# Eight-core decoder layer: a second queue for x, VectorE's eviction of x, halved transposes, 1 MB pieces

**Profile.** The page is one execution under the profiler, slowest core; times in us unless marked ns, Lnnn a source line. Parts: engine busy times, 40 slices in busy tenths (PEclk is TensorE's granted clock), DMA queues, the critical chain, the costliest instruction groups (busy, mean ns, idle before and its releaser), DMA issues.

```text
span 233.4 us, 3854 instructions; the slowest of 8 cores (226.4 to 233.4 us)
## 1 busy us (share of the span) xinstructions
PE 147.4 (63%) x1466; PEld 103.4 (44%) x1466; DVE 127.8 (55%) x407; ACT 53.3 (23%) x125; POOL 52.3 (22%) x70
## 2 busy tenths in 40 slices
PE   8899999999997999979888200005406050605045
PEld 8678898987764568656553100002102020202022
DVE  0351577997984137861209844897444343444461
ACT  2252716144342466562011000200000000000000
POOL 5000000557001000140004773006505142230000
PEclk9999999999999799995898755556655555565557
DMA  6999999999999999999922999999999999999990
GB/s 135 266 326 315 341 320 306 280 277 257 303 248 275 335 273 294 204 350 268 298 81 46 337 302 277 321 350 348 323 354 334 347 334 345 345 336 350 329 383 25
DMA packets 13842, 67.31 MB, mean 288 GB/s; under 512 B 1536, under 2 KB 2176, under 8 KB 9472
## 3 DMA queue, kind: packets, MB, share of 16 engines
q1 hardware_dynamic: 8928, 33.51, 48.2%
q0 software_dynamic: 4896, 33.56, 42.4%
HBM read 66.93 MB, written 0.13 MB: 287 GB/s over the span
## 4 chain that ended last, share of the span: by engine, by line
DMA 69%; PE 9%; issue 8%; DVE 7%; SPq 3%; POOL 2%; ACT 1%
DMA W<-in_uv,E 23%; DMA W<-in_wq 12%; DMA W<-in_gk 11%; DMA W<-in_w 7%; DMA W<-in_wout 7%; DMA W<-in_own 6%; PE PS L952 4%; PE PS L926 3%; DMA W<-in_gq 3%; DVE E L1582 2%; POOL W L589 2%; SPq L450 1%; DVE E L1231 1%; ACT E L1077 1%; DVE E L1568 0%
## 5 line engine op out<-in xcount | busy, mean ns | idle before, releaser
L952 PE MATMUL PS<-W,E 128*32 128x256 f32 x256 | 26.7, 593 | 74.2 <-DVE E L1568 74.2
L1582 DVE SCALAR_TENSOR_TENSOR E<-W,PS 128x1024 f32<-128x1024 f32 x32 | 38.5, 1220 | 36.4 <-DMA W<-in_uv,E 36.4
L952 PEld LDWEIGHTS PS<-W,E 128*32 128x32 f32 x256 | 10.9, 160 | 89.9 <-DVE E L1568 51.8
L589 POOL DMA_INDIRECT W<-in_uv,E x30 | 28.3, 945 | 44.5 <-PE PS L952 34.4
L1124 ACT ACTIVATE E<-E 128x4 f32<-128x4 f32 (+1 forms) x9 | 1.8, 205 | 76.1 <-DVE E L1582 76.1
L511 POOL TENSOR_TENSOR E<-E,MHALF 128x1 f32<-128x1 f32 (+4 forms) x8 | 6.6, 822 | 51.6 <-DVE E L1467 14.2
L690 PE MATMUL PS<-E,W 128*128 128x256 f32 x64 | 15.0, 386 | 0.5 <-ACT E L1077 0.5
L695 PE MATMUL PS<-W,E 128*128 128x256 f32 x64 | 14.9, 383 | 0.2 <-DVE E L1418 0.2
L648 PE MATMUL PS<-E,W 128*128 128x256 f32 x64 | 14.4, 381 | 0.0
L1077 ACT ACTIVATE E<-PS 128x256 f32<-128x256 f32 (+5 forms) x25 | 9.2, 384 | 22.9 <-PE PS L926 9.6
L695 PEld LDWEIGHTS PS<-W,E 128*128 128x128 f32 x64 | 11.9, 190 | 2.2 <-DVE E L1418 0.6
(11 more groups left out here) (275 smaller groups left out, 244.5 us busy)
## 6 DMA issues: line engine op xcount, KB each, us to landing
W<-in_wq SPq DMA_DIRECT2D x16, 512.0 KB, 7.4
W<-in_own SPq DMA_DIRECT2D x8, 524.0 KB, 7.2
W<-in_w SPq DMA_DIRECT2D x8, 512.0 KB, 7.8
W<-in_wout SPq DMA_DIRECT2D x8, 512.0 KB, 7.8
W<-in_gk SPq DMA_DIRECT2D x3, 1024.0 KB, 17.0
W<-in_kv SPq DMA_DIRECT2D x1, 2048.0 KB, 22.2
W<-in_gq SPq DMA_DIRECT2D x4, 512.0 KB, 7.4
W<-in_xkv SPq DMA_DIRECT2D x3, 520.0 KB, 10.0
```

Of the source, the lines that this page charges most:

```text
L589: g.indirect_dma_start(pair(n), None, dram["uv"], bass.IndirectOffsetOnAxis(EROW[:, n:n + 1], 0)).then_inc(row_in[n % RING], 16)
L952: last = mm(b[rows(j), 0:YW], COEFZ[:, n], ring(n, 1)[:, j * YW:(j + 1) * YW], start=n == 0, stop=n == ALL - 1)
L1582: v.scalar_tensor_tensor(four(JUNK[n % 2]), four(ring(n, 0)), 1.0, PS[:, k:k + JJ, 0:YW], ALU.mult, ALU.mult, accum_out=DOTS[:, n:n + 1]). ...
```

**Timings so far.**

| what | value |
|---|---|
| median of 3 runs | 234.51 us (234.18 to 235.08) |
| the profiled execution | 235.62 us, span 233.4 us on its slowest core (core 4) |
| spans of the 8 cores | 226.4 to 233.4 us |
| busy: PE, DVE, ACT, POOL | 147.4, 127.8, 53.3, 52.3 us |
| PE busy from 20 to 35 us and from 42 to 60 us | 15.00 of 15, 17.77 of 18 us |
| DMA from 42 to 60, 80 to 100, 100 to 116.4 us | 260, 270, 300 GB/s |
| DMA from 116.7 to 128.4 us | share 0.21 |
| DMA from 160 to 200 us | share 0.99, 341 GB/s |
| a piece of wq, issue to landing | 7.4 us |
| issue of the last 8 pieces of wq | from 100.71 us, over 13.17 us |
| first and last gather of whole pairs issued | 124.4 and 193.2 us |

**Reference program.**

```python
h = _rmsnorm(x, attn_norm[l]); proj = h @ w_in[l]
o_a = _nsa(q_a, kc, vc, ks_, vs_, kw, vw, gate_a, ...)      # compressed, selected, windowed attention
o_b = _gdn(qkv_b, z_b, a_b, b_b, ...)                        # gated DeltaNet, chunked
x = x + jnp.concatenate([o_a, o_b], axis=-1) @ w_out[l]      # x1
# _peer(_rmsnorm(x1)): per head the top 16 of 128 x 128 product keys
qry = hf @ w_query
...
act = jax.nn.gelu(jnp.einsum('td,thkd->thk', xb, u_tab[eb]))
coef = gb * act
out = jnp.einsum('thk,thkd->td', coef, v_tab[eb])            # x1 + out is the result
```

**Patch.** SyncE issues the first and third transfer of `XKV_STEPS`, ScalarE the second and fourth on its own queue. The job `x` (evict to SBUF) goes from ScalarE to VectorE and ahead of `vtok 1`; the orders around it are changed; `o` takes its compressed part last. `y 1` is added to X in two halves and `h2t` becomes two jobs. The pieces are 1 MB, two under way, and the coefficients are made for two gathers at a time, right behind their dot products.

```diff
-    ("r1",), ("s", 2), ("s", 3), ("r1t",), ("kvv", 1), ("sc",), ("vtok", 0), ("vtok", 1), ("x",), ("pt", 0), ("xt",), ("pt", 1),
-    ("r0",), ("pt", 2), ("r0t",), ("pct",), ("pt", 3), ("og",), ("o",), ("ot",), ("y", 0), ("y", 1), ("h2t",)] + routed
+    ("r1",), ("s", 2), ("s", 3), ("r1t",), ("kvv", 1), ("sc",), ("vtok", 0), ("x",), ("vtok", 1), ("pt", 0), ("xt",), ("pt", 1),
+    ("r0",), ("pt", 2), ("r0t",), ("pt", 3), ("og",), ("pct",), ("o",), ("ot",), ("y", 0), ("y", 1), ("h2t", 0), ("h2t", 1)] + routed
 ... (vector)
-    ("kqt",), ... ("s", 2), ("s", 3), ("sc",), ("rr", 1), ("vtok", 1), ("xt",), ("pcs",), ...
+    ("kqt",), ... ("s", 2), ("s", 3), ("sc",), ("x",), ("rr", 1), ("xt",), ("vtok", 1), ("pcs",), ...
 ... (scalar)
-    ("s", 2), ("s", 3), ("kvv", 1), ("sc",), ("vtok", 0), ("x",), ("pt", 0), ("pt", 1), ("r0",),
-    ("pt", 2), ("r0t",), ("pct",), ("pt", 3), ("o",), ("ot",), ("h2t",)] + routed
+    ("s", 2), ("kvv", 1), ("s", 3), ("sc",), ("vtok", 0), ("pt", 0), ("r0",),
+    ("pt", 1), ("r0t",), ("pt", 2), ("pt", 3), ("pct",), ("o",), ("ot",), ("h2t",)] + routed
...
-AHEAD = 4
+AHEAD = 2
-for name, n in (("gk3", 2), ("own", 8), ("w1_0", 4), ("w1_1", 4), ("gq", 4), ("wout", 8),
-                ("wq0_0", 4), ("wq0_1", 4), ("wq1_0", 4), ("wq1_1", 4)):
+for name, n in (("gk3", 1), ("own", 4), ("w1_0", 2), ("w1_1", 2), ("gq", 2), ("wout", 4),
+                ("wq0_0", 2), ("wq0_1", 2), ("wq1_0", 2), ("wq1_1", 2)):
-CHUNKS = [(i, i + 4) for i in range(0, ALL - 4, 4)] + [(ALL - 4, SPLIT), (SPLIT, ALL)]
+CHUNKS = [(i, i + 2) for i in range(0, ALL, 2)]
...
 # sync
-            for i, (cols, _) in enumerate(XKV_STEPS):
+            for i in (0, 2):
+                cols = XKV_STEPS[i][0]
                 sp.dma_start(XKV[:, cols], dram["xkv"][:, cols]).then_inc(xkv_in[i], 16)
 # scalar
+            for i in (1, 3):
+                cols = XKV_STEPS[i][0]
+                act.dma_start(XKV[:, cols], dram["xkv"][:, cols]).then_inc(xkv_in[i], 16)
...
 # tensor, "o"
-                    evacuated(pe, "pct")
-                    evacuated(pe, "c2v")
-                    mm(b[:, 0:P], VBD[0:32].rearrange("p g d -> p (g d)"), PCT[0:32, :], start=True, stop=False)
 ... (the 16 products with VSW, then)
+                    evacuated(pe, "pct")
+                    evacuated(pe, "c2v")
+                    for g in range(GROUPS):
+                        d = slice(g * DH, (g + 1) * DH)
+                        last = mm(b[d, 0:P], VBD[0:32, g], PCT[0:32, :], start=False, stop=True)
 # tensor, "h2t"
-                    warm(b, 2)
-                    evacuated(pe, "y", 1)
-                    transposes(b, [X[:, f * P:(f + 1) * P] for f in range(2)])
+                    if T == 0:
+                        warm(b, 2)
+                    pe.wait_ge(s["x1_half"], 1)
+                    if T == 1:
+                        evacuated(pe, "y", 1)
+                    transposes(b, [X[:, T * P:(T + 1) * P]])
 # tensor, "q": the chunks with f = 0 first, behind ("h2t", 0), then those with f = 1, behind ("h2t", 1)
 # vector, "y 1"
-                    release(v.tensor_tensor(X, X, b[:, 0:YW], ALU.add), *job)
+                    v.tensor_tensor(X[:, 0:P], X[:, 0:P], b[:, 0:P], ALU.add).then_inc(s["x1_half"], 1)
+                    release(v.tensor_tensor(X[:, P:YW], X[:, P:YW], b[:, P:YW], ALU.add), *job)
 # vector, after each dot product
-                if n > CHUNKS[made][1] or n == CHUNKS[made][1] and n >= SPLIT:
+                if n + 1 == CHUNKS[made][1]:
                     coefficients(made)
                     made += 1
-            for c in range(made, len(CHUNKS)):
-                coefficients(c)
```

More of the change, by code:

```diff
@@ L164, in orders @@
         ("ownr",), ("w32", 4), ("p32", 4), ("c2k",), ("c2v",), ("p5",), ("kcr",), ("gqt", 0), ("gqt", 1), ("vb", 3), ("p6",),
[1 row of a table removed]
-        ("vtok", 1), ("xt",), ("pcs",), ("og",), ("norm",), ("y", 0), ("y", 1), ("h2t",)] + routed
[1 row of a table added]
+        ("vtok", 1), ("pcs",), ("og",), ("norm",), ("y", 0), ("y", 1), ("h2t", 0), ("h2t", 1)] + routed
     scalar = lead + [
@@ L169, in orders @@
         ("own",), ("inverse", 3), ("h1",), ("kt", 0), ("kt", 1), ("h1t",), ("w5",), ("inverse", 4), ("gq",), ("p5",), ("qt",), ("w6",), ("gqt", 1), ("kc",), ("kq",), ("vb", 3),
-        ("s", 0), ("s", 1), ("r1t",), ("s", 2), ("s", 3), ("kvv", 1), ("sc",), ("vtok", 0), ("x",), ("pt", 0), ("pt", 1), ("r0",),
-        ("pt", 2), ("r0t",), ("pct",), ("pt", 3), ("o",), ("ot",), ("h2t",)] + routed
+        ("s", 0), ("s", 1), ("r1t",), ("s", 2), ("kvv", 1), ("s", 3), ("sc",), ("vtok", 0), ("pt", 0), ("r0",),
+        ("pt", 1), ("r0t",), ("pt", 2), ("pt", 3), ("pct",), ("o",), ("ot",), ("h2t",)] + routed
     gpsimd = [("kx", 0), ("kx", 1), ("kk", 1), ("rot", 0), ("rot", 1), ("own",), ("c2k",), ("gqt", 1), ("lq",), ("rr", 0), ("kvv", 1), ("rr", 1), ("og",), ("ss",)]
@@ L390, in build @@
                  "egs_ready bg_ready eg_ready darg_ready dexp_ready conv_ready silu_ready norms_ready l2_ready "
-                 "ti_init acb_ready inv_zero ti_diag tt_diag tt_off qconv_ready qsilu_ready sqq_ready nq_ready qd_ready nr1_ready rr_ready ends_ready xk_gain xk_mean "
+                 "ti_init acb_ready inv_zero ti_diag tt_diag tt_off qconv_ready qsilu_ready sqq_ready nq_ready qd_ready nr1_ready rr_ready x1_half ends_ready xk_gain xk_mean "
                  "xk_rstd kr_ready xq_mean xq_gain xq_rstd xr_ready gate_exp y_ready kc_mean kc_rstd kcr_ready scm_ready "
@@ L897, in run @@
                         for k in range(NT):
-                            last = mm(b[g * DH:(g + 1) * DH, 0:P], VSW[:, k, 2 * br + g], PT[u][:, k], start=False,
-                                      stop=br == 1 and k == NT - 1)
+                            mm(b[g * DH:(g + 1) * DH, 0:P], VSW[:, k, 2 * br + g], PT[u][:, k], start=br == 0 and k == 0, stop=False)
+                    evacuated(pe, "pct")
[3 more added lines that the diff above has]
+                        last = mm(b[d, 0:P], VBD[0:32, g], PCT[0:32, :], start=False, stop=True)
                     end(last)
@@ L916, in run @@
                 elif kind == "h2t":
-                    warm(b, 2)
-                    evacuated(pe, "y", 1)
-                    transposes(b, [X[:, f * P:(f + 1) * P] for f in range(2)])
+                    if T == 0:
[4 more added lines that the diff above has]
+                    transposes(b, [X[:, T * P:(T + 1) * P]])
                 elif kind == "q":
-                    evacuated(pe, "h2t")
                     for i in range(2):
                         landed(pe, f"wq{T}_{i}")
[L924 to L927, removed]
+                    for f in range(2):
+                        evacuated(pe, "h2t", f)
+                        for c in range(f, DC, 2):
+                            for j in range(JJ):
+                                last = mm(b[rows(j), 0:256], H2T[:, f, (c // 2) * OWN:(c // 2 + 1) * OWN],
+                                          WQ[T][j // 2][:, c, j % 2], start=c == 0, stop=c == DC - 1)
                     end(last)
@@ L1055, in run @@
                     A(SQQ, QC, ACT.Square).then_inc(s["sqq_ready"], 1)
-                elif kind in ("kc", "w5", "w6", "kq", "x", "r0", "r0t", "kvct", "pt", "kt", "qt", "pct", "o", "ot", "qyt", "q", "gq", "h1"):
+                elif kind in ("kc", "w5", "w6", "kq", "r0", "r0t", "kvct", "pt", "kt", "qt", "pct", "o", "ot", "qyt", "q", "gq", "h1"):
                     full(act, *job)
@@ L1064, in run @@
                         "w6": lambda: (W6[0:HALF], b[0:HALF, :].rearrange("p (n c) -> p n c", c=HALF)),
-                        "kq": lambda: (TURN[kind], b[:, 0:P]), "x": lambda: (TURN[kind], b[:, 0:P]), "r0": lambda: (TURN[kind], b[:, 0:P]),
+                        "kq": lambda: (TURN[kind], b[:, 0:P]), "r0": lambda: (TURN[kind], b[:, 0:P]),
                         "r0t": lambda: (RT0, b[:, 0:GH * OWN].rearrange("p (h t) -> p h t", h=GH)),
@@ L1085, in run @@
                 elif kind == "h2t":
+                    act.wait_ge(s["x1_half"], 1)
                     evacuated(act, "y", 1)
@@ L1394, in run @@
                                             b[HALF:P, :].rearrange("p (n c) -> p n c", c=HALF), -1.0, None, ALU.mult), *job)
-                elif kind == "r1":
+                elif kind in ("r1", "x"):
                     full(dve, *job)
-                    release(v.tensor_copy(TURN["r1"], b[:, 0:P]), *job)
+                    release(v.tensor_copy(TURN[kind], b[:, 0:P]), *job)
                 elif kind == "r1t":
@@ L1525, in run @@
                     dve.wait_ge(load_in["x"], 16)
-                    release(v.tensor_tensor(X, X, b[:, 0:YW], ALU.add), *job)
-                    evacuated(dve, *job)
+                    if T == 0:
+                        release(v.tensor_tensor(X, X, b[:, 0:YW], ALU.add), *job)
+                        evacuated(dve, *job)
+                        return
```

(10 more changed lines are left out.)

**Estimate beforehand.** Compute was taken to bound the kernel until about 122 us, DMA engines filled by gathers from about 128 to 226 us. Gains of 0.6, 1.0, 0.5 and 0.3 us, 2.4 less some 0.2, gave 232.3 us, range 230.6 to 234.4.

**Outcome.** New time over old: 0.9884, so faster.

| | before | after |
|---|---|---|
| median | 234.34 us of 4 runs (233.59 to 235.08) | 231.55 us of 4 runs (231.02 to 232.37) |
| ratio | 1 | 0.9884, 95% interval 0.984 to 0.9928 |
| profiled execution, span of its slowest core | 235.62 us, 233.4 us (core 4) | 231.69 us, 229.9 us (core 6) |
| spans of the 8 cores | 226.4 to 233.4 us | 226.0 to 229.9 us |

What follows compares the result with a forecast made beforehand.

Steps and rivals of the forecast that it cites:

- The frame: Whole kernel: compute bounds it until about 122 us, then gathers at some 340 GB/s; earlier routing moves the whole gather phase.
- Start: Loading of x, four issues taking 2.3 us on one queue: two queues save part of the issue time, 0.6 us.
- Order and halves: DeltaNet's tail to first query product: x on VectorE saves about 1.0 us, halved transposes overlapping add and eviction 0.5 us.
- The 1 MB pieces: Weight loads: same bytes under way, wq0 has about 8 us to spare, so nothing counted.
- The strongest way to slower: Weight loads: queue runs dry, wq0 over 10 us later, TensorE waits; about 236.5 us; slower by over 0.5%: 0.09.
- End: After the last gathers: 16 matmuls remain instead of 64, but last coefficients come about 0.3 us later; gain 0.3 us.
- small instructions: Whole kernel: the additional small instructions cost some 0.2 us, taken off the summed gains.

**Why the prediction was right in its sum, and wrong in its terms.**

The measured 231.55 us lie 0.8 us below the forecast of 232.3, inside the range from 230.6 to 234.4; that the sum came out so near was luck, as the terms below show. The main cause of the gain is the stretch from the attention scores to the first query product: 20.3 us before, 16.9 us after, on the mean of 8 cores. With only the new orders, the eviction of x by VectorE and the halved transposes this stretch took 17.2 us, and the kernel 231.26 us against 235.42 us (a ratio of 0.9829). All stretches in this section are means of the 8 cores of one profile for each kernel.

**The frame.** It said that TensorE's chain sets the start of the routing, and that the gather phase moves with it at the rate of the DMA engines. That held: from the first query product to the last add both kernels need 114.2 us, although the last gather of a whole pair was issued at 180.0 us instead of 193.2, on the slowest core of each. The DMA engines gave 341 GB/s from 160 to 200 us in both.

**Start, forecast -0.6 us, measured +2.2: the step that failed.** The prediction said of the four transfers that bring x and the first weights: "Two queues save part of that issue time, but the bytes still share the engines." The second half of that sentence was what mattered. The issue time was saved (1.6 us for 3.0), yet the first transfer could be used at 7.9 us instead of 5.9, on the mean, as the first two now arrive within a microsecond of each other. TensorE can start with one alone, so it starts later. The Trainium skill says in "DMA: Bandwidth & Descriptors", under "Queues, rings and completion order", that each DMA engine goes round the queues that have work, a packet at a time; the near-joint arrival agrees with that. TensorE then idled 1.3 to 3.7 us behind its warm-up products, and on four cores the clock fell to 1.2 GHz for 3.4 to 6.8 us. The products with the weights `gk` began at 18.7 instead of 16.5 us. With the transfers put back on one queue, all else as after, they began at 16.5 us again. This undid SyncE's earlier issue of the weights (1.63 us for 3.07) as well; which of the two delays the first transfer was not taken apart.

**Order and halves, forecast -1.5 us, measured -3.4.** The mechanism was the forecast one: x was stuck behind four evictions of ScalarE, and TensorE idled 1.24 us for it. By the kernel before with three filler products in that wait, which took the clock's fall away and left the order as it was, 1.4 us of the 3.4 are the clock (20.3 to 18.9 us). The order is 1.4 us (18.9 to 17.5, in a kernel with the new orders and whole transposes), where 1.0 was forecast, the halves 0.4 us (17.54 to 17.17), where 0.5 was forecast, and 0.2 us more came with the rest of the change. All three kernels that have the 1 MB pieces and the new orders need 16.9 us, with one queue or two and with coefficients for two gathers or four, so these 0.2 us probably belong to the pieces. The clock was the missing term. It stood in the page of the kernel before, whose slices are 5.8 us long:

```profile
PE   8899999999997999979888200005406050605045
PEclk9999999999999799995898755556655555565557
```

"PEclk" has a 5 from 105 to 111 us and an 8 behind it on the slowest core, with PE at 9 and 8 tenths, and the granted 0.79 of 100 to 116.4 us was left unpriced. A core with that fall needed 21.2 to 21.3 us here (20.0 with a short one), a core without it 19.0 to 19.1.

The Trainium skill says in "TensorE: Matmul & The Clock Gate", under "What's actually happening", that TensorE's clock is throttled by default and that activity releases it. The runs agree, and show how little idleness was enough here: with the 1.24 us wait among small products, 7 of 16 cores in two kernels fell; with the wait filled or gone, none of 48 cores in six kernels. The length of the wait alone does not decide it: at the start of the two kernels with two queues four cores that idled 3.2 to 3.7 us kept the full clock, and nine that idled 2.0 to 2.9 us fell, out of ten such cores.

**The 1 MB pieces, forecast 0.** "I count nothing for them" also failed: with the pieces alone the kernel took 233.71 us against 235.42 (0.9934), and the way from the products with the weights `own` to the attention scores took 29.6 us instead of 30.5. The query weights had time to spare, as the prediction said: with the pieces alone the first half of them landed 6.6 to 13.1 us ahead of the first query product. The gain came elsewhere. Timeline of the kernel before, core 4:

```profile
71.49 0.53 PE L759 MATMUL PS<-E 64*64 64x32 f32 x11
...
73.43 0.78 PE L759 MATMUL PS<-E 64*64 64x32 f32 x21 [1.41 <-issue]
```

and of the kernel after, core 6:

```profile
74.73 1.12 PE L760 MATMUL PS<-E 64*64 64x32 f32 x32
```

TensorE stops within one job of 32 like products, none of which reads loaded data; the stop is put down to "issue", and is not a wait for a piece. With 512 KB pieces seven of 8 cores of the kernel before show such a stop of 0.6 to 1.8 us between 70 and 82 us; in the kernel after three have one, of at most 0.8 us. A packet of 16 KB of the instruction queue starts at 71.1 us on core 4, and in the kernel before each of the stops begins 0.8 to 1.9 us behind the start of such a packet on its core, so a late fetch of instructions behind the loads is a possible reason. Core 1 has these packets too and no stop; no run tested the reason, and it stays open. The strongest way to slower, a queue that runs dry, did not come: from 40 to 60 us the cores got 270 to 292 GB/s with the pieces alone and 262 to 291 before.

**End, forecast -0.3 us, measured -0.1.** The backlog went, and the time did not. In the gather phase of the kernel after TensorE stays at 1.2 GHz throughout (0.50, before 0.58), 16 products take 1.94 us, and the gelu and the coefficients now stand between the last dot products. With the coefficients made for four gathers again, all else as after, the granted clock from 128 to 222 us was 0.51 to 0.57 on the 8 cores where it was 0.50 on all of them, and the time 0.986 of before, against 0.9884: no effect that the intervals of 0.4% to 0.8% can show.

In sum, on the mean of the cores (start, pieces, order and halves, gather phase with the end): +2.2 - 1.3 - 3.4 + 0 = -2.5 us, where the forecast had -0.6 + 0 - 1.5 - 0.3 + 0.2 (small instructions) = -2.2 us, in the order start, pieces, order and halves, end. The miss at the start (2.8 us) and the gains not counted (1.9 and 1.3 us) nearly cancel; the right total does not vouch for the terms. The two lowest ratios that were timed, 0.9829 and 0.9838, are of kernels that keep x on one queue; their intervals overlap with that of the whole change.

**What to carry to other kernels.**

Splitting a row of transfers over two queues is no gain if the consumer can start with the first of them: what counts is when the first lands, not when the last is issued. Where TensorE waits about a microsecond among small products, price the fall of its clock with the wait, as it may cost more than the wait itself; filler products are a cheap test of how much. And cut the spans of all cores at common events before crediting a gain: one core's repair shows in the time only if no other core is as late.

**What the runs showed of the hardware that was not expected.**

- The granted clock fell to 1.2 GHz behind a 1.24 us wait on 5 of 8 cores of one kernel and 2 of 8 of another, and on none of 8 once three filler products cut the wait to about 0.48 us. It stayed there for 3.4 to 6.9 us. Whether a core falls is not set by the program alone: cores with the same wait went both ways.
- Stops of up to 2.6 us between 70 and 82 us, on core 4 of the kernel before inside a run of 32 like products: on 7 or 8 of 8 cores in the four kernels with 512 KB pieces, on 3 to 7, and mostly shorter ones, in the four with 1 MB pieces. In six of these kernels the clock fell behind such a stop on one to three cores.
- Issuing the last whole gathers 13 us earlier left the rate, 341 GB/s, and the time of the gather phase, 114.2 us, as they were.
- With coefficients for two gathers, so 16 products at a time, the granted clock from 128 to 222 us was 0.50 on 15 of 16 cores in two kernels and 0.51 on the last, and with coefficients for four gathers 0.51 to 0.60 in the six others, at no cost in time that could be measured.
